# A modulated layer on one core: the last modulation units go to ScalarE and POOL, top-2 experts by counting pairs, first gate buffers re-cut

## The diff under test

Units 10 and 11: ScalarE multiplies the eight rows of the unit in place by their factors, POOL adds them up in three steps, and VectorE's `ada_sums(10)` and `ada_sums(11)` go. The two best experts: instead of two rounds of maximum, first match and removal, all 64 pairs of a group are compared, and an expert is taken when fewer than two others stand ahead of it; what only the weights need comes after the mask. The first gate buffers hold two rows (of eight) of all four experts instead of four rows of two, `in_used` goes up by one after each buffer, and SyncE's order of issue and its waits are changed.

```diff
         rt = sb("rt", [P, 16, TT, EG])
         within8 = sb("within8", [P, 2, TT, EG])
         msk = sb("msk", [P, TT, E])
+        earlier = sb("earlier", [P, EG, EG])
         ohe = sb("ohe", [P, TT, E])
         cnt = sb("cnt", [P, 4])
         pos_i = sb("pos_i", [P, TT], I32)
...
         gate_w = [ap.rearrange("p (j f) -> p j f", j=KD) for ap in gate_slot]
         up_w = [ap.rearrange("p (j f) -> p j f", j=KD) for ap in up_slot]
         down_w = [ap.rearrange("p (j d) -> p j d", j=KF) for ap in down_slot]
-        first_gate_w = [ap.rearrange("p (k j f) -> p k j f", k=2, j=UJ) for ap in gate_slot]
+        first_gate_w = [ap.rearrange("p (k j f) -> p k j f", k=QE, j=2) for ap in gate_slot]
         taken[0] = 2 * KD * F
         xgT = front([KD, P])
         pick = front([TT, P])
...
         hidT = front([KF, P])
         y_sb = front([D])
         xgT_flat = xgT.rearrange("p j s -> p (j s)")
+        pair_gap = place.rearrange("p t s -> p (t s)")[:, 0:TT * EG * EG].rearrange(
+            "p (t a b) -> p t a b", t=TT, a=EG)
+        pair_tie = place.rearrange("p t s -> p (t s)")[:, TT * EG * EG:2 * TT * EG * EG].rearrange(
+            "p (t a b) -> p t a b", t=TT, a=EG)
         square_out = [xgT_flat[:, 0:U], xgT_flat[:, U:2 * U], hid, ea]
 
         ps = ctx.enter_context(nc.psum_tensor("ps", [P, 8, 512], F32))
...
                 sp.dma_start(down_slot[k], expert_view(down_rows, ex)).then_inc(down_full[k], 16)
 
             def load_first_gate(u):
-                sp.dma_start(gate_slot[u].rearrange("p (k n) -> p k n", k=2),
-                             gate_rows[u % 2 * 2:u % 2 * 2 + 2][:, :, u // 2 * UJ * F:(u // 2 + 1) * UJ * F]
+                sp.dma_start(gate_slot[u].rearrange("p (k n) -> p k n", k=QE),
+                             gate_rows[0:QE][:, :, u * 2 * F:(u + 1) * 2 * F]
                              .rearrange("e p n -> p e n")).then_inc(gate_full[u], 16)
 
-            for u in (0, 1):
-                sp.wait_ge(*unit_used(NU - RING + u))
-                load_first_gate(u)
+            sp.wait_ge(*unit_used(NU - RING))
+            load_first_gate(0)
             sp.wait_ge(weighted_ready, H)
             load_first_gate(2)
+            sp.wait_ge(*unit_used(NU - RING + 1))
+            load_first_gate(1)
+            sp.wait_ge(*unit_used(NU - RING + 2))
+            load_up(0, 0)
             sp.wait_ge(pv_done, 1)
             sp.wait_ge(yT_conv, 1)
             load_first_gate(3)
-            for k, n in enumerate((2, 5, 3, 6)):
+            for k, n in ((1, 5), (3, 6), (2, 3)):
                 sp.wait_ge(*unit_used(NU - RING + n))
                 load_up(k, k)
             sp.wait_ge(*unit_used(NU - RING + 4))
...
 
             def down_and_gates(i):
                 here, there = (i % QUADS) * QE, ((i + 1) % QUADS) * QE
-                sp.wait_ge(in_used, i * (2 * NG) + 2)
+                sp.wait_ge(in_used, i * (2 * NG) + 1)
                 load_down(3, here + 3)
-                load_gate(1, there + 1)
-                sp.wait_ge(in_used, i * (2 * NG) + NG)
-                for k in (2, 3):
+                for k in (1, 2, 3):
+                    sp.wait_ge(in_used, i * (2 * NG) + k + 1)
                     load_gate(k, there + k)
                 return there
 
...
                            allow_small_or_imprecise_dtypes=True))
             step(nc.gpsimd.iota(rev[:, :], pattern=[[-1, EG]], base=EG, channel_multiplier=0,
                            allow_small_or_imprecise_dtypes=True))
+            step(nc.gpsimd.memset(earlier[:, :, :], 1.0))
+            step(nc.gpsimd.affine_select(out=earlier[:, :, :], in_=earlier[:, :, :], compare_op=ALU.is_gt, fill=0.0,
+                                    base=0, pattern=[[1, EG], [-1, EG]], channel_multiplier=0))
             pool.sem_inc(consts, 1)
+
+            for u in (10, 11):
+                w = ring[unit_index[("ada", u)] % RING]
+                pool.wait_ge(unit_scaled, u - 9)
+                step(nc.gpsimd.tensor_tensor(w[:, 0:4 * U], w[:, 0:4 * U], w[:, 4 * U:8 * U], ALU.add))
+                step(nc.gpsimd.tensor_tensor(w[:, 0:2 * U], w[:, 0:2 * U], w[:, 2 * U:4 * U], ALU.add))
+                pool.wait_ge(fold_done, 10)
+                nc.gpsimd.tensor_tensor(part[:, u % 2, :], w[:, 0:U], w[:, U:2 * U], ALU.add).then_inc(part_read, 1)
 
 
         @block.tensor
...
             def gate_first():
                 pe.wait_ge(hidT_ready, 1)
                 pe.wait_ge(xg_lo, 1)
-                for h in range(2):
-                    pe.wait_ge(gate_full[2 * h], 16)
-                    pe.wait_ge(gate_full[2 * h + 1], 16)
-                    if h:
+                for u in range(NG):
+                    pe.wait_ge(gate_full[u], 16)
+                    if u == NG // 2:
                         pe.wait_ge(xg_hi, 1)
-                    for jj in range(UJ):
+                    for j in (2 * u, 2 * u + 1):
                         for k in range(QE):
                             last = mm(ps_gate[SLOTS * k:SLOTS * (k + 1), :],
-                                      xgT[:, h * UJ + jj, SLOTS * k:SLOTS * (k + 1)],
-                                      first_gate_w[2 * h + k // 2][:, k % 2, jj, :],
-                                      start=(h * UJ + jj == 0), stop=(h * UJ + jj == KD - 1))
-                    last.then_inc(in_used, 2)
+                                      xgT[:, j, SLOTS * k:SLOTS * (k + 1)], first_gate_w[u][:, k, j % 2, :],
+                                      start=(j == 0), stop=(j == KD - 1))
+                    last.then_inc(in_used, 1)
 
             def up_all(q, landed):
                 for k in range(QE):
...
             nc.scalar.copy(b_sb, channels(ps_p)).then_inc(b_ready, 1)
             act.wait_ge(convy_ready, 1)
             nc.scalar.activation(b_sb, conv_y[:, :, :], ACT.Square).then_inc(convsq_ready, 1)
+            act.wait_ge(c_ready, 1)
+            for u in (10, 11):
+                n = unit_index[("ada", u)]
+                act.wait_ge(ring_full[n % RING], 16 * (n // RING + 1))
+                for j in range(KD):
+                    w = ring[n % RING][:, j * U:(j + 1) * U]
+                    last = nc.scalar.activation(w, w, ACT.Copy, scale=cvec[:, 2, j:j + 1])
+                last.then_inc(unit_scaled, 1)
             act.wait_ge(g_first, 1)
             nc.scalar.activation(g_work[:, 0:2, :], channels(ps_p)[:, 0:2, :], ACT.Exp, scale=-1.0).then_inc(g_exp, 1)
             act.wait_ge(convms_done, 1)
...
                 step(v.tensor_reduce(dst, turned if u in BY_DVE else turned[:, :, ::32], AX.X, ALU.add))
                 tt(dst, dst, mod_bias[:, u // 2, :], ALU.add).then_inc(fold_read, 2)
 
-            def ada_sums(u, rows=range(KD)):
+            def ada_sums(u):
 
                 n = unit_index[("ada", u)]
                 w = ring[n % RING][:, :].rearrange("p (j f) -> p j f", j=KD)
                 dst = part[:, u % 2, :]
                 dve.wait_ge(ring_full[n % RING], 16 * (n // RING + 1))
                 dve.wait_ge(fold_done, u - 1)
-                for j in rows:
+                for j in range(KD):
                     if j == 0:
                         step(ts(dst, w[:, 0, :], cvec[:, 2, 0:1], None, ALU.mult))
                     elif j < KD - 1:
...
             dve.wait_ge(pv_done, 1)
             tt(router_s, router_w[:, :, :], scale_a[:, 1, :].unsqueeze(2).broadcast_to([P, KD, G + E]),
                ALU.mult).then_inc(router_scaled, 1)
-            ada_sums(10)
-            ada_sums(11, range(3))
 
 
             def residual(t, n, src, gate):
...
                 for n, src in ((0, ps_s), (1, ps_q)):
                     dve.wait_ge(wout_done, 2 * t + n + 1)
                     residual(t, n, src[:, t * U:(t + 1) * U], gate_mix)
-                    if (t, n) == (0, 1):
-                        ada_sums(11, range(3, 6))
                     if (t, n) == (1, 0):
                         hT_half(0)
-                        ada_sums(11, range(6, KD))
             dve.wait_ge(shift_read, 1)
             ts(shift_diag[:, :], ident[0:G + E, 0:G + E], shift_col[:, 0:1], None, ALU.mult).then_inc(diag_ready, 1)
             hT_half(1)
...
             ohe4 = ohe.rearrange("p t (g e) -> p t g e", g=G)
             step(tt(ohe4, elg, group_hot.unsqueeze(3).broadcast_to([P, TT, G, EG]), ALU.mult))
             step(v.tensor_reduce(rt[:, 6, :, :], ohe.rearrange("p t (g e) -> p t e g", g=G), AX.X, ALU.add))
-            below_top(rt[:, 6, :, :], EG, rt[:, 4, :, :], rt[:, 7, :, :], rt[:, 8, :, :], col(0))
-            step(stt(rt[:, 9, :, :], rt[:, 8, :, :], -3.0e38, rt[:, 4, :, :], ALU.mult, ALU.add))
-            below_top(rt[:, 9, :, :], EG, rt[:, 5, :, :], rt[:, 7, :, :], rt[:, 10, :, :], col(3))
-            step(tt(within8[:, 1], rt[:, 8, :, :], rt[:, 10, :, :], ALU.add))
-            dve.sem_inc(second_found, 1)
+            mine = rt[:, 6, :, :].unsqueeze(3).broadcast_to([P, TT, EG, EG])
```

(15 more changed lines are left out.)

## The computation

```python
mod = jax.nn.silu(c) @ ada_w[l] + ada_b[l]          # ada_w is 1024 x 6144: 12 units of 512 columns
shift_m, scale_m, gate_m, shift_f, scale_f, gate_f = jnp.split(mod[:, None, :], 6, axis=-1)
h = rms_norm(x, norm_mix_g[l]) * (1.0 + scale_m) + shift_m
x = x + gate_m * mixer(h, ...)                       # w_in, retention and short convolution, w_out
h = rms_norm(x, norm_ffn_g[l]) * (1.0 + scale_f) + shift_f
x = x + gate_f * hier_moe(h, ...)                    # gate_f: modulation units 10 and 11
...
# hier_moe: top-1 group, then top-2 of its 8 experts
g_top, g_idx = lax.top_k(softmax(t @ wg + bg), 1)
e_sel = (t @ we + be).reshape(n, 4, 8) at g_idx
e_top, e_idx = lax.top_k(softmax(e_sel), 2)
e_w = e_top / sum(e_top) * g_top                     # combine: e_w at the two chosen experts, 0 elsewhere
out += einsum((silu(t @ w_gate[e]) * (t @ w_up[e])) * combine[:, e], w_down[e])
```

## The kernel as it stood

| what | before |
|---|---|
| median of three runs (lowest to highest) | 635.05 us (634.8 to 635.82) |
| the profiled execution: its own time, its span | 636.05 us, 634.3 us |
| busy: TensorE, VectorE, ScalarE, POOL | 424.3, 199.5, 62.1, 10.3 us |
| moved by DMA | 247.91 MB, mean 391 GB/s |
| mean granted TensorE clock | 0.865 of full speed |

### One profiled run, no edit

The page is one execution under the profiler, slowest core; times in us unless marked ns, Lnnn a source line. Parts: engine busy times, 40 slices in busy tenths (PEclk is TensorE's granted clock), DMA queues, the critical chain, the costliest instruction groups (busy, mean ns, idle before and its releaser), DMA issues.

```text
span 634.3 us, 6366 instructions
## 1 busy us (share of the span) xinstructions
PE 424.3 (67%) x2613; PEld 206.0 (32%) x2613; DVE 199.5 (31%) x336; ACT 62.1 (10%) x123; POOL 10.3 (2%) x54
## 2 busy tenths in 40 slices
PE   1689999999999862970495079209813960695384
PEld 0234788576465420420141024003401420241021
DVE  1056647779981610320041022103200410030203
ACT  3131010122131100000010001000100100010102
POOL 3020000000000000000000000000000000000000
PEclk9979999999998995996699579758975995698888
DMA  9999997959599999999999999999999999999993
GB/s 303 388 324 386 386 387 290 329 214 428 208 362 377 428 430 430 423 431 428 430 429 428 429 428 430 429 429 425 428 428 429 426 429 429 430 428 427 422 403 149
DMA packets 42608, 247.91 MB, mean 391 GB/s; under 512 B 5700, under 2 KB 5724, under 8 KB 29791
## 3 DMA queue, kind: packets, MB, share of 16 engines
q1 hardware_dynamic: 42590, 247.68, 95.8%
HBM read 246.63 MB, written 1.05 MB: 390 GB/s over the span
## 4 chain that ended last, share of the span: by engine, by line
PE 57%; DMA 33%; SPq 4%; DVE 4%; issue 1%; ACT 1%; DVEq 0%; ACTq 0%
DMA ring<-in_expert_w_gate 28%; PE ps L753 18%; PE ps L568 9%; PE ps L789 8%; PE ps L556 7%; PE ps L741 5%; PE ps L667 4%; DMA ring<-in_ada_w 4%; SPq L451 3%; DMA ring<-in_expert_w_down 2%; DVE arena L1343 1%; PE ps L775 1%; DVE arena L1399 1%; PE ps L539 1%; PE ps L547 1%
## 5 line engine op out<-in xcount | busy, mean ns | idle before, releaser
L753 PE MATMUL ps<-ring,arena 128*32 128x512 f32 x736 | 122.1, 650 | 155.6 <-DMA ring<-in_expert_w_gate 143.7
L753 PEld LDWEIGHTS ps<-ring,arena 128*32 128x32 f32 x736 | 34.0, 119 | 242.1 <-issue 240.5
L1384 DVE TENSOR_SCALAR arena<-arena 128x512 f32<-128x512 f32 x8 | 3.4, 426 | 233.2 <-ACT arena L1003 233.2
L753 PE MATMUL ps<-arena 128*32 128x512 f32 x224 | 64.8, 743 | 0.0
L789 PE MATMUL ps<-late_gate,arena 128*32 128x512 f32 x256 | 56.9, 594 | 11.0 <-DVE arena L1399 10.3
L789 PE MATMUL ps<-ring,arena 128*32 128x512 f32 x256 | 56.8, 594 | 0.0
L568 PE MATMUL ps<-late_gate,ring 128*128 128x256 f32 x256 | 56.7, 380 | 0.0
L568 PEld LDWEIGHTS ps<-late_gate,ring 128*128 128x128 f32 x256 | 48.2, 190 | 7.6 <-issue 1.1
L556 PE MATMUL ps<-ring,late_gate 128*128 128x512 f32 x96 | 43.8, 614 | 2.0 <-ACT late_gate L926 2.0
L747 PE MATMUL ps<-arena 128*128 128x512 f32 x64 | 29.6, 603 | 11.9 <-DVE arena L1395 10.1
L1083 DVE SCALAR_TENSOR_TENSOR part<-ring,cvec,part 128x512 f32<-128x512 f32 x48 | 36.1, 752 | 1.6
(11 more groups left out here) (211 smaller groups left out, 338.4 us busy)
## 6 DMA issues: line engine op xcount, KB each, us to landing
ring<-in_expert_w_up SPq DMA_DIRECT2D x32, 2048.0 KB, 26.4
ring<-in_expert_w_gate SPq DMA_DIRECT2D x16, 2048.0 KB, 14.4
arena<-in_expert_w_gate SPq DMA_DIRECT2D x16, 2048.0 KB, 18.9
ring<-in_expert_w_down SPq DMA_DIRECT2D x14, 2048.0 KB, 12.0
late_gate<-in_expert_w_down SPq DMA_DIRECT2D x14, 2048.0 KB, 34.0
ring<-in_ada_w SPq DMA_DIRECT2D x12, 2048.0 KB, 17.1
ring<-in_w_in SPq DMA_DIRECT2D x7, 2048.0 KB, 17.6
ring<-in_w_out SPq DMA_DIRECT2D x2, 2048.0 KB, 10.0
```

The source lines that it names most:

```text
L753: last = mm(dst[SLOTS * k:SLOTS * (k + 1), :], xgT[:, j, SLOTS * k:SLOTS * (k + 1)], w[k][:, j, :], start=(j == 0), stop=(j == KD - 1))
```

## On the chip

New time over old: 0.9951, so close to no change.

| what | before | changed |
|---|---|---|
| median of the runs timed side by side (19 each) | 636.06 us | 632.97 us |
| ratio to the kernel before, 95% interval | | 0.9951 (0.9937 to 0.9965) |
| the profiled execution: its own time, its span | 636.05 us, 634.3 us | 634.74 us, 633.0 us |
| busy: VectorE, ScalarE, POOL | 199.5, 62.1, 10.3 us | 196.9, 72.1, 27.6 us |

A forecast was written before the change was run, and what follows sets the result against it. The prediction took transfers to bound the kernel from 240 us on, at 428 GB/s. Savings of 1.0 us (choice of experts) and 1.75 us (earlier buffer release) summed to 2.75 us, giving 632.3 us, within 631.0 to 634.2.

The forecast's parts named there:

- The prediction's sum: Two savings on the path to the restart of the weight stream, 1.0 and 1.75 us, together 2.75 us.
- The bound: From 240 us on: transfers limit the kernel, 428 GB/s at a full DMA share.
- the last gap, around 202 us: Expert weight stream, 374 GB/s in that stretch: SyncE waits 7.3 us for the first half of the first gate matmuls.
- The earlier loads: Two up matrices load earlier as SyncE's 17.2 us wait goes; alone brings little, but clears the queue before the restart.
- The release of the first gate buffers by quarters of the gate matmuls: First gate matmuls: a quarter frees a buffer after 1.75 us instead of the half's 3.5, saving 1.75 us.
- The choice of experts: Routing, 188.05 to 190.67 us: 2.62 us becomes about 1.5, saving 1.1 us, of which 1.0 was taken.
- The other side: POOL's additions slow: up matrices land behind the restart, TensorE waits in the first quad, about 637 us; chance of slower 0.08.

## Looking back

### Why the prediction was right, and what was missing from it

The cause of the gain: SyncE may restart the stream of expert weights earlier, and the queue is empty by then. Counted from the end of the output projection, and with the gather equally fast, the restart came after 20.44 us in the kernel before and after 17.95 us in the changed one, 2.5 us sooner; the timed gain is 3.1 us (ratio 0.9951, interval 0.9937 to 0.9965). The prediction's sum was 2.75 us less.

- The bound. The prediction said that from 240 us on transfers set the pace, and that the end moves only if the stream runs dry for less time ahead of that. That held: in the long stretch both kernels move 426 to 428 GB/s. It also took the last gap, around 202 us, for the one to be narrowed, and that was half right. The sum prices the restart and not the gap, so it stands, but the gap that the prediction read was mostly the work of a slow gather in that one execution: in a second execution of the kernel before, with a fast one, the stream ran at 426, 410 and 401 GB/s from 198 to 204 us. What stood idle there too was the stretch from 159 to 175 us, at 240 and 195 GB/s, while SyncE waited for the sums of the last two modulation units. The changed kernel fills most of that stretch (437 and 316 GB/s); a gap then opens at 198 to 202 us (229 and 205 GB/s), which the earlier restart keeps short.
- The earlier loads bring little alone, but clear the queue. With only the sums of the last two modulation units moved to ScalarE and POOL, and their two up matrices loaded earlier, the kernel took 1.0013 of the time before (0.9994 to 1.0032), and the transfers stood at 0 GB/s from 198 to 202 us. With everything but that move, it took 0.9987 (0.9970 to 1.0003): the restart was as early as in the changed kernel, but two late up matrices kept the queue full across it, and the next quad's first gate matrix landed 68.46 us after the end of the output projection, against 68.31 in the kernel before with an equally fast gather and 65.80 to 66.74 in the changed one. Neither half alone is told from no gain by its interval. The parts do not add up one by one; here the early restart paid only when nothing was queued.
- The release of the first gate buffers by quarters of the gate matmuls, priced at 1.75 us. From the first of these matmuls to the restart it was 3.86 us before (198.12 to 201.98) and 2.14 us after (196.68 to 198.82): 1.72 us. With the release by halves put back, the ratio was 0.9980, 1.8 us less of a gain, and the trace of that run gives 1.7 us once its slow gather is taken off.
- The choice of experts, priced at 1.0 us, was the term that was mis-sized. The mask does come 1.1 us sooner (1.51 us instead of 2.62, the five operations at 0.2 to 0.3 us each as estimated), but the six operations put behind it delay the next step by 0.3 us: 0.8 us reach the gather (190.67 to 191.92 us, from mask to positions, was 1.25 us; 190.53 to 192.10 is 1.57). With the old choice put back the restart came 0.8 us later. The timing of that run says 2.5 us, uncertain by some 1.4 us by the two intervals; whether more hangs on the choice than the trace shows stays open.
- What was missing: TensorE's granted clock. In the first profile of the kernel before it stood at 0.50 from 194 to 196 us (half speed, 1.2 GHz) and the gather took 5.47 us; in the changed kernel's it stayed at 1.00 (2.4 GHz) and the gather took 3.84. Between those two traces the restart came 4.15 us sooner, and 1.63 us of that is the gather and was not earned by the change: a second execution of the kernel before had 3.84 us. Over eight executions of six kernels the gather was slow in three. Whether it is slow more often in one kernel than in another is not settled by eight, and so neither is whether the 0.6 us between 2.5 and 3.1 are that or the spread of the timing. The sum of 2.75 us is therefore best held against the 2.5; how much of its nearness to the 3.1 is luck stays open with the 0.6.
- The other side, POOL so slow, or so much in VectorE's way, that TensorE waits in the first quad. It began to happen and had room: POOL took 8.2 us for a unit (4.5, 2.4 and 1.3 us), was done at 162 us, and made VectorE wait for some 8.6 us in all (four places: 4.94, 2.05, 1.07 and 0.53 us over what the same operations took before), while the output projection came to be only 0.2 us longer (24.25 us for the stretch that took 24.04).

### What to carry to other kernels

When one queue of transfers is the bound, look for the last time it runs dry and ask two things of that gap: what event lets the issuer go on, and whether the queue is empty when it does. Here, loading earlier what is needed later gained nothing by itself (1.0013 of the time before); it made room for an earlier restart, and the restart was bought by releasing buffers in smaller pieces and by shortening the chain in front of the first release. And compare two single traces only after asking which of their differences would come out the same in a second execution.

### What the runs showed of the hardware

POOL's additions held up some VectorE operations and not others. In the changed kernel's timeline (start us, us) the first fence is POOL, the second VectorE; the third is VectorE's same product in the kernel before:

```profile
153.65 4.51 POOL L516 TENSOR_TENSOR ring<-ring 128x2048 f32<-128x2048 f32 x1
158.24 2.41 POOL L517 TENSOR_TENSOR ring<-ring 128x1024 f32<-128x1024 f32 x1
```

```profile
154.39 0.69 DVE L1262 TENSOR_TENSOR arena<-arena,ps 128x512 f32<-128x512 f32 x1
155.11 5.82 DVE L1265 SCALAR_TENSOR_TENSOR arena<-arena,small_cols 128x256 f32<-128x256 f32 x2
```

```profile
153.69 0.88 DVE L1240 SCALAR_TENSOR_TENSOR arena<-arena,small_cols 128x256 f32<-128x256 f32 x2
```

The operation that takes one input from PSUM ran at its usual 0.69 us in the middle of a POOL addition. The two products whose tensor inputs both lie in SBUF took 5.82 us instead of 0.88 and ended at 160.93 us, just behind POOL's second addition (160.65). The Trainium skill, SBUF — State Buffer, section "SBUF: two separate sides", says that VectorE and GpSimd (POOL) share one pair of ports as an exclusive lock, which a VectorE operation with two SBUF inputs needs when the GpSimd operation reads SBUF, and which is held for a whole instruction. These rows agree: the products end only when the two additions, which read SBUF, are through. The Trainium skill, GPSIMD Engine Reference, section 3.1, gives 4497 ns for an addition of 2048 float32 elements; the trace agrees with 4.51 and 4.53 us.

A tiny operation can wait too. This VectorE product by a constant has a single tensor input, of 8 columns; in the changed kernel it met POOL's first addition (129.42 to 133.95 us) and ended at 133.97 us, and in the kernel before, without POOL, it took 0.17 us:

```profile
131.75 2.22 DVE L1236 TENSOR_SCALAR late_gate<-late_gate 128x8 f32<-128x8 f32 x1
```

```profile
130.99 0.17 DVE L1211 TENSOR_SCALAR late_gate<-late_gate 128x8 f32<-128x8 f32 x1
```

TensorE's granted clock fell to half speed in the gather behind an idle time of 1.85 us in one execution of the kernel before, and did not fall behind 1.83 us in another; with the buffers released by halves it fell in the gather behind 0.72 us. That gather took 5.29 us. The idle time just ahead did not decide it.
